# A filler chunk spread over an attention stage, or dense behind it, with the attention pipeline one item deeper

### What does this kernel compute?

```python
# first_block, the mixer
o_a = nsa_attention(...)      # 16 heads in 4 groups: a compressed, a selected and a window branch
o_b = mla_attention(...)      # 16 heads
mixed = (jax.nn.sigmoid(gate_a) * (o_a @ w_o_nsa[l])
         + jax.nn.sigmoid(gate_b) * (o_b @ w_o_mla[l]))
h = h + mixed @ w_out[l]
```

### What does the change do?

The filler units and all that served them are taken out: `fill`, `fill_plan`, `fill_ends`, `fill_out`, `fill_step`, `conv_half`, their semaphores, and the separate sigmoid `second_gate`. Chunk 0 of `gate_b` becomes a dense chunk (C_GB0) directly behind the attention stage, and the roundings o_rounded(2), o_rounded(3) and o_rest(2), o_rest(3) of the second branch's output run beside it. The values come four items behind the scores (DEPTH = 4), and the transposes stay two behind (MID = 2). `prob` and `probT` get a third buffer each; VectorE scales item m-1 before it copies item m-2 out; ScalarE copies probabilities out after the exponential of the newer item instead of before it. All later chunks move by one place, so the two `acc` tiles swap roles from there on.

```diff
+        prob3 = sb("prob3", [P, 2, CAUSAL], F32, B_AT + 5 * KB)
+        probT3 = sb("probT3", [P, 2, CAUSAL], F32, B_AT + 28 * KB)
+        p_of = lambda p: prob[:, p % 3 - 1] if p % 3 else prob3
+        pT_of = lambda p: probT[:, p % 3 - 1] if p % 3 else probT3
...
-        DEPTH = 3
+        MID, DEPTH = 2, 4
...
# sync: loads
-            for half in range(2):
-                for kt in range(0, KT, FILL_KT):
-                    group(win, O_GB + half * FILL_COLS, kt, FILL_KT, FILL_COLS)
+            chunks(win, O_GB, 0)
...
# tensor: attend
                     if ms[0] <= m - deep:
                         end_of(m - deep)
-                    if ms[0] <= m - deep + 1 <= ms[-1]:
-                        middle_of(m - deep + 1)
-                    fill(FILL.get(m, 0))
+                    if ms[0] <= m - MID <= ms[-1]:
+                        middle_of(m - MID)
...
# tensor: behind attend
+            chunk(ahi, alo)
             for half in range(2):
                 chunk(bhi, blo, 8, kt0=8 * half,
                       hook={j: lambda n=2 * half + j: pe.wait_ge(o_lo, n + 1) for j in range(2)})
-            pe.wait_ge(fill_free, 2)
...
# scalar: attend
+                back = MID
                 for m in range(calls[0][0], calls[0][-1] + 1 + back):
-                    fill_step(m)
                     if m - DEPTH in calls[0] and group_end(m - DEPTH):
                         o_out(m - DEPTH)
...
+                    if m in calls[0]:
+                        front_of(m)
+                    probs_of(m - back)
...
# scalar: behind attend
             o_out(calls[0][-1])
-            conv(1)
-            w.n["used"] += 4
-            o_rounded(2)
-            o_rounded(3)
-            fill_out(1)
+            block_of(4, {1: lambda: o_rounded(2), 2: lambda: o_rounded(3)},
+                     ev=lambda: take(lambda t: gb0[:, t, :], ACT.Sigmoid, R_X))
...
# vector: attend
-                for m in range(ms[0], ms[-1] + 1 + deep):
+                for m in range(ms[0], ms[-1] + 1 + MID):
                     if m <= ms[-1]:
                         front_of(m)
-                    for step, k in ((middle_of, m - deep + 1), (scale_of, m - 1)):
+                    for step, k in ((scale_of, m - 1), (middle_of, m - MID)):
                         if k in ms:
                             step(k)
...
# vector: behind attend
-            conv(1)
-            w.n["used"] += 4
-            o_rest(2)
-            o_rest(3)
+            block_of(4, {1: lambda: o_rest(2), 2: lambda: o_rest(3)})
```

More of the change, by code:

```diff
@@ L321, in build @@
         rtmp2 = nc.alloc_sbuf_tensor_at("rtmp2", [P, 4, HEADS * ROPE // 2], F32, offset=base + B_AT + 28 * KB)
-        pc_s = nc.alloc_sbuf_tensor_at("pc_s", [P, TT, HPG, NC], F32, offset=base + B_AT + 4 * KB)
-        pc = nc.alloc_sbuf_tensor_at("pc", [P, TT, HPG, 32], F32, offset=base + B_AT + 5 * KB)
-        pcT = nc.alloc_sbuf_tensor_at("pcT", [P, TT, P], F32, offset=base + B_AT + 6 * KB)
+        pc_s = sc("pc_s", [TT, HPG, NC])
+        pc = nc.alloc_sbuf_tensor_at("pc", [P, TT, HPG, 32], F32, offset=base + B_AT + 4 * KB)
+        pcT = nc.alloc_sbuf_tensor_at("pcT", [P, TT, P], F32, offset=base + B_AT + 31 * KB)
         grows = nc.alloc_sbuf_tensor_at("grows", [P, P], F32, offset=base + P_AT + 4 * KB)
@@ L381, in build @@
         gate_sig, out_ready, z_rstd = sem("gate_sig"), sem("out_ready"), sem("z_rstd")
-        fill_free, gate_b0 = sem("fill_free"), sem("gate_b0")
-        mm_half, w_hi_half = sem("mm_half"), sem("w_hi_half")
+        mm_half = sem("mm_half")
         xa_front, xa_prep, xa_max, xa_exp, xa_pt, xa_pts, xa_ptv, xa_v, xa_pv, xa_o = map(sem, (
@@ L410, in bank @@
         def bank(m):
-            return (fronts(m) - fronts(calls[0][0]) + C_MIX) % 2
+            return (fronts(m) - fronts(calls[0][0]) + C_GB0) % 2
         def released(m):
@@ L422, in build @@
         C_QKV, C_GA0, C_UQ, C_UK, C_UV = 0, 9, 10, 13, 15
[L423 to L427, removed]
+        C_GB0, C_MIX, C_OUT, C_KX, C_QX, C_XO = 17, 18, 32, 36, 37, 38
+        C_FF, C_IN2, C_O2, C_GUD, C_PLE, C_PG = 42, 74, 88, 92, 126, 130
+        G_XV, FILL_KT, FILL_COLS = 111, 8, 256
         ga0 = qkv[:, :, O_CQ:O_CQ + COLS]
         gb0 = qkv[:, :, O_KC:O_KC + COLS]
[L431 to L441, removed]
         def group_of(it):
@@ L455, in group_end @@
             return it["kind"] == "attn" and it["pair"] == 1 and it["br"] in (0, 2)
[L457 to L467, removed]
+        xa, xb = acc[C_QX % 2], acc[1 - C_QX % 2]
         def fronts(m):
             return sum(it["kind"] != "cmp" for it in items[:m + 1])
-        DEPTH = 3
+        MID, DEPTH = 2, 4
         def taken_by(eng, c):
@@ L862, in value_of @@
                 return vm[:, t, hd * DV:(hd + 1) * DV]
[L864 to L872, removed]
             def unit(u, g0, into, act_hi, act_lo):
@@ L961, in middle_of @@
                                 last = nc.tensor.transpose(tb[0][:, n * COLS + b * P:n * COLS + (b + 1) * P],
-                                                           prob[:, p % 2, n, b * P:(b + 1) * P], ident)
+                                                           p_of(p)[:, n, b * P:(b + 1) * P], ident)
                         last.then_inc(pt_done, 1)
@@ L996, in end_of @@
                                 last = nc.tensor.matmul(o[n * DV:(n + 1) * DV, tk * P:SEQ], value_of(it, hd, tk),
-                                                        probT[:, p % 2, n, 2 * tk * P:(2 + tk) * P],
+                                                        pT_of(p)[:, n, 2 * tk * P:(2 + tk) * P],
                                                         start=first and tk == 0, stop=it["br"] != 1 and tk == 1,
@@ L1091, in x_units @@
                 for u in range(x_done[0], x_done[0] + n):
-                    unit(u, G_XV, acc[1][:, u // KT * COLS:(u // KT + 1) * COLS], bhi, blo)
+                    unit(u, G_XV, xb[:, u // KT * COLS:(u // KT + 1) * COLS], bhi, blo)
                 x_done[0] += n
@@ L1110, in _ @@
             x_units(4)
-            x_scores(1, acc[0])
+            x_scores(1, xa)
             x_probs(0, tb[1])
@@ L1114, in _ @@
             x_probs(1, tb[0])
-            x_values(0, acc[0][:, 0:COLS])
+            x_values(0, xa[:, 0:COLS])
             x_units(10)
             x_turn_out(0)
-            x_values(1, acc[0][:, COLS:2 * COLS])
+            x_values(1, xa[:, COLS:2 * COLS])
             fresh()
@@ L1495, in _ @@
             two(2, lambda t: vm[:, t, col(0)], R_CKV)
[L1497 to L1523, removed]
             def o_out(m):
@@ L1543, in o_rounded, with front_of @@
                 last.then_inc(o_hi, 1)
+            def front_of(m):
+                it = items[m]
+                s = acc[bank(m)]
+                f = it.get("fam")
+                if it["kind"] == "prep":
+                    n = 2 * SEQ if (f, it["what"]) == ("nsa", "k") else 4 * SEQ
+                    d = DHEAD[f]
+                    scale = d ** -0.5 if it["what"] == "q" else 1.0
+                    k0 = 0
+                    if (f, it["what"]) == ("nsa", "k"):
+                        k0 = KS_AT
+                        if it["g"] == 0:
+                            act.wait_ge(cmp_end, 1)
+                        nc.scalar.activation(kT[0:d, it["slot"], KC_AT:KS_AT],
+                                             kccT[:, it["g"] * NC:(it["g"] + 1) * NC], ACT.Copy)
+                    act.wait_ge(front, fronts(m))
+                    nc.scalar.activation((qT if it["what"] == "q" else kT)[0:d, it["slot"], k0:k0 + n],
+                                         s[0:d, 0:n], ACT.Copy, scale=scale).then_inc(prep_done, 1)
+                elif it["kind"] == "cmp":
+                    act.wait_ge(cmp_sub, it["n"] + 1)
+                    nc.scalar.activation(pc_s[:, :, :, :], pc_s[:, :, :, :], ACT.Exp).then_inc(cmp_exp, 1)
+                elif it["kind"] == "attn":
+                    act.wait_ge(max_done, it["n"] + 1)
+                    p = it["p"]
+                    for n in range(2):
+                        for t in range(TT):
+                            bs = [b for b, (tq, _) in enumerate(BLOCKS[f]) if tq == t]
+                            at, end = bs[0] * P, (bs[-1] + 1) * P
+                            c0, c1 = score_cols(it, t)
+                            last = nc.scalar.activation(
+                                p_of(p)[:, n, at:end], s[:, n * COLS + c0:n * COLS + c1], ACT.Exp,
+                                bias=negmax[:, p % 2, n * TT + t:n * TT + t + 1],
+                                accum_out=sums[:, p % 4, n * TT + t:n * TT + t + 1])
+                    last.then_inc(exp_done, 1)
@@ L1545, in attend, with probs_of @@
+            def probs_of(m):
+                if m in calls[0] and items[m]["kind"] == "attn":
+                    f, p = items[m]["fam"], items[m]["p"]
+                    act.wait_ge(pt_done, items[m]["n"] + 1)
```

(54 more changed lines are left out.)

### Where does the old version spend its time?

The page is one execution under the profiler, slowest core; times in us unless marked ns, Lnnn a source line. Parts: engine busy times, 40 slices in busy tenths (PEclk is TensorE's granted clock), DMA queues, the critical chain, the costliest instruction groups (busy, mean ns, idle before and its releaser), DMA issues.

```text
span 2786.3 us, 30416 instructions
## 1 busy us (share of the span) xinstructions
PE 2771.9 (99%) x13185; PEld 2308.9 (83%) x13185; DVE 1496.8 (54%) x1215; ACT 1229.0 (44%) x1293; POOL 14.8 (1%) x28
## 2 busy tenths in 40 slices
PE   9999999999999999999999999999999999999999
PEld 7888778888888888888888888888888888888887
DVE  5455764455465445455455684665555455544555
ACT  5335664345554343343444544444433333333453
POOL 0000000000000000000000000000000000000000
PEclk9999999999999999999999999999999999999999
DMA  7745036555455565555556654545655555566555
GB/s 235 218 146 165 31 118 204 192 192 200 166 181 186 193 195 182 196 183 194 186 192 205 201 182 152 180 160 182 215 187 194 189 189 187 192 195 196 172 183 174
DMA packets 256437, 508.15 MB, mean 182 GB/s; under 512 B 8162, under 2 KB 18992, under 8 KB 255408
## 3 DMA queue, kind: packets, MB, share of 16 engines
q1 hardware_dynamic: 254112, 495.61, 54.2%
q0 software_dynamic: 2016, 10.36, 1.1%
q10 hardware_dynamic: 176, 0.23, 0.0%
HBM read 504.08 MB, written 2.10 MB: 182 GB/s over the span
## 4 chain that ended last, share of the span: by engine, by line
PE 98%; DVE 1%; ACT 1%; issue 0%; DVEq 0%; ACTq 0%
PE acc L679 30%; PE acc L680 30%; PE acc L684 30%; PE tb L665 2%; PE acc L945 1%; ACT prob L1588 1%; PE tb L996 0%; PE tb L961 0%; DVE negmax L2071 0%; PE acc L887 0%; PE acc L884 0%; PE acc L886 0%; PE tb L1163 0%; PE tb L809 0%; PE acc L924 0%; PE acc L897 0%
## 5 line engine op out<-in xcount | busy, mean ns | idle before, releaser
L1838 DVE TENSOR_TENSOR wlo<-raw,whi 128x2048 fp32r<-128x2048 f32 (+1 forms) x465 | 1063.9, 2289 | 862.1 <-ACT whi L1345 861.2
L1345 ACT ACTIVATE whi<-raw 128x2048 fp32r<-128x2048 f32 (+1 forms) x465 | 889.3, 1914 | 982.7 <-PE acc L684 777.1
L679 PE MATMUL acc<-whi,ahi 128*128 128x512 f32 (+1 forms) x1968 | 767.0, 391 | 0.4 <-DVE alo L1930 0.4
L680 PE MATMUL acc<-whi,alo 128*128 128x512 f32 (+1 forms) x1968 | 761.6, 388 | 0.0
L679 PE MATMUL acc<-whi,bhi 128*128 128x512 f32 x1528 | 596.8, 391 | 0.0
L680 PE MATMUL acc<-whi,blo 128*128 128x512 f32 x1528 | 594.6, 389 | 0.0
L684 PE MATMUL acc<-wlo,ahi 128*128 128x512 f32 (+1 forms) x1968 | 484.1, 387 | 0.0
L679 PEld LDWEIGHTS acc<-whi,ahi 128*128 128x128 f32 x1968 | 370.3, 188 | 75.1 <-DVE wlo L1927 0.9
L680 PEld LDWEIGHTS acc<-whi,alo 128*128 128x128 f32 x1968 | 370.4, 188 | 73.9
L684 PEld LDWEIGHTS acc<-wlo,ahi 128*128 128x128 f32 x1968 | 367.2, 188 | 75.4
L684 PE MATMUL acc<-wlo,bhi 128*128 128x512 f32 x1528 | 377.8, 389 | 0.0
(11 more groups left out here) (339 smaller groups left out, 1559.3 us busy)
## 6 DMA issues: line engine op xcount, KB each, us to landing
raw<-in_w_ff SPq DMA_DIRECT2D x128, 1024.0 KB, 5.2
raw<-in_w_in SPq DMA_DIRECT2D x119, 1024.0 KB, 5.1
raw<-in_w_gate SPq DMA_DIRECT2D x44, 1024.0 KB, 5.1
raw<-in_w_up SPq DMA_DIRECT2D x44, 1024.0 KB, 5.1
raw<-in_w_down SPq DMA_DIRECT2D x44, 1024.0 KB, 5.0
raw<-in_w_out SPq DMA_DIRECT2D x16, 1024.0 KB, 5.2
raw<-in_w_o SPq DMA_DIRECT2D x16, 1024.0 KB, 5.1
raw<-in_w_ple_gate SPq DMA_DIRECT2D x16, 1024.0 KB, 5.0
```

Source lines behind the costliest of these rows:

```text
L679: nc.tensor.matmul(out_(t), hi[:, kt, tt(t)], whi[:, slot, wc(k)], start=first and k == 0, stop=False)
L680: nc.tensor.matmul(out_(t), lo[:, kt, tt(t)], whi[:, slot, wc(k)], start=False, stop=False)
L1345: nc.scalar.activation(whi[:, g % SPLIT, 0:n_], raw[:, g % RAW, 0:n_], ACT.Copy).then_inc(w_hi, 1)
L1838: V.tensor_tensor(wlo[:, g % SPLIT, 0:n_], raw[:, g % RAW, 0:n_], whi[:, g % SPLIT, 0:n_].bitcast(F32), ALU.subtract).then_inc(w_lo, 1)
```

### What were the times without the change?

| | |
|---|---|
| median of 3 runs | 2789.37 us (2788.86 to 2789.41) |
| the profiled execution's own time | 2788.05 us |
| its span | 2786.3 us |
| TensorE busy | 2771.9 us (99%) |
| VectorE busy | 1496.8 us (54%) |
| ScalarE busy | 1229.0 us (44%) |
| granted TensorE clock, mean | 0.999 of full speed |
| chain that ended last, by engine | PE 98%, DVE 1%, ACT 1% |

### What was expected?

The prediction took TensorE to bound the attention stage as it does the rest. Adding 5.9 us of waits to 2789.4 us and taking off 0.9 us for the dense chunk gave 2794.4 us; 2794 predicted, 8 in 10 between 2786 and 2803 us.

### Faster or slower?

Change in run time: +0.85%.

| | before | after |
|---|---|---|
| median | 2789.37 us (2788.86 to 2789.41) | 2812.90 us (2810.13 to 2814.91) |
| ratio, with its 95% interval | | 1.0085 [1.0072, 1.0099] |
| span of the profiled execution | 2786.3 us | 2808.3 us |

The change made the kernel 23.5 us slower. The page of the kernel after: its span, TensorE's row, and the chain by engine.

A forecast was written before the change was run, and what follows sets the result against it.

The forecast's parts named there:

- TensorE bounds the stage, and its own attention work is 92 us: Attention stage, about 266 to 387.8 us: TensorE is the limit; 121.5 us less 23.0 filler and 6.6 waits leaves 92 us.
- The work moved is the same to about 1 us: TensorE: 23.0 us of filler leaves the stage, a 22.1 us dense chunk follows it; about 1 us in the change's favour.
- The waits rise from 6.6 us to about 12.5 us: TensorE's waits in the attention stage: 6 to 7 us behind late steps, 1 to 2 at the start, 4 to 5 at the end.
- the sum: Whole kernel's forecast time: 2789.4 + 5.9 - 0.9 = 2794.4 us.
- How the waits were sized: In 40 us from 310 us, without filler and conversions: TensorE 30.3 us, VectorE 28.0 us, over 90% of TensorE's load.
- The deeper order takes away the 3.0 us of waits on the copy: Attention stage: values four items behind instead of three remove 3.0 us of copy waits, but not those behind compression chains and exponentials.
- The rival, that the extra depth covers VectorE's chains: Attention stage: waits stay at 6 us, the dense chunk's 1 us remains, about 2788 us; given no chance of its own.
- the small loss that was forecast: Whole kernel: 2794 us predicted after the change; slower by over 0.2% given 0.42.
- no change beyond 0.2%: Whole kernel: time within 0.2% of before, given 0.50, against 0.08 for faster and 0.42 for slower.

### Why was the prediction wrong?

The main cause of the 23.5 us: TensorE didn't set the pace of the attention stage once the filler was gone, so most of the filler's 23 us had been free. Behind the stage the same chunk costs its 22 us in full. With the filler taken out and the old order kept, the kernel took 2807.73 us, 18.7 us more than before, because the stage became only 3.9 us shorter. The new order is the rest: with the filler kept and only the order changed, the kernel took 2793.69 us, 4.7 us more than before. Together they are why the stage ended at 388.09 us without the filler and at 387.85 us with it. The free time was also measured the other way round: with 20.8 us of dummy matmuls put into the changed kernel where the filler had stood, it took 2810.63 us in place of 2812.90. With twice as many it took 2825.45 us, so about 27 us of the stage were free.

Point by point:

- *TensorE bounds the stage, and its own attention work is 92 us.* The 92 us were about right: with ScalarE's order put back TensorE was busy for 99.3 of 126 us, of which 2 us were the dense chunk and about 1.6 us came from a clock of 0.91 between 272 and 290 us. That TensorE bounds the stage held only with the filler in it: it was busy for 119.25 of 126 us because the filler gave it something to do in the gaps. Waits of 6.6 us didn't mean that only 6.6 us were free.
- *The work moved is the same to about 1 us, 23.0 us of filler against 22.1 us of dense chunk.* This fits: with the stage ending 0.2 us later, about 22 us of dense chunk account for the difference of the spans, 22.0 us.
- *The waits rise from 6.6 us to about 12.5 us, 6 to 7 of them inside the stage, 1 to 2 at its start and 4 to 5 at its end.* This is the step that failed. TensorE's waits were 20.7 us and its idle time 21.3 us of 126: 3.7 us at the start (264 to 272 us), 14.6 us inside and 3.0 us at the end (370 to 390 us). So the end was overrated, and the inside was more than twice what was forecast. On top, TensorE's work in the stage took about 8.5 us longer at the lower clock, which the sum didn't have at all. Together they fill the 23 us that the filler left behind.
- *How the waits were sized.* They were sized by load: VectorE at 28.0 of TensorE's 30.3 us. After the change VectorE was busy for 13.8 us of 20, close to the 14.0 that this sizing had, so the load was right and said nothing of the waits. The waits come from steps on three engines that follow one another. The largest gaps are at the compression items, where VectorE's six small operations hold back the next maximum, and with it the exponential and the copy. With the four compression items left out, the time fell by 17.9 us (the profiled stage by 15.4 us), of which about 5 us were TensorE's own work. The other part is the round trip of a score bank, read from the chain between 357 and 372 us and not tried alone: masks and scores take 1.7 us, the maximum 1.0, the exponential 1.7, 4.58 us from one write of the bank to the next. That it sets the pace everywhere is ruled out by the 17.9 us, for then only about 5 us would have gone. How the 14.0 us of waits that were left divide between the round trip and the order of work on VectorE and ScalarE wasn't tried.
- *The deeper order takes away the 3.0 us of waits on the copy.* It did, and made new ones: with the filler kept and only the order changed, the kernel took 2793.69 us, 4.7 us more than before. Compression transposes waited 4.9 us for ScalarE's copy, which now stands behind the newer exponential. With ScalarE's order alone put back in the changed kernel the time was 2810.67 us, not to be told apart from the changed kernel's, and TensorE's idle time grew from 21.3 to 26.7 us. So no single part of the new order was shown to carry its price.
- *The rival, that the extra depth covers VectorE's chains.* It didn't happen: every run with the extra depth in it was slower than the kernel before, the one with the filler kept too.

The sign of the small loss that was forecast was right, and its size was off by a factor of five: 4.6 us forecast, 23.5 us measured, with no change beyond 0.2% held the likeliest.

The half-speed clock isn't the main cause, though it is in the trace. With the dummy matmuls the clock was 1.00 over the stage, and with ScalarE's order put back 0.99, against 0.93 in the changed kernel, and both took its time within the interval. In the second of them 5.4 us less busy time stood against 5.4 us more idle time, so most of the slower work lay in time that TensorE would have waited. No run changed the clock alone, and the changed kernel's three executions differ by 4.8 us with the longer ones at the lower clock, so a share of a few us is left open.

The Trainium skill, Perfetto Trace Analysis, section Optimization Strategy, says that where the most-contended engine changes over time, "performance may be improved by interleaving those regimes". The kernel before did this, and the run with the filler taken out alone puts its worth at 18.7 us here.

### What carries over to other kernels?

An engine that is 95% busy with filler in a stage isn't thereby the stage's limit. Before filler is moved out, look at the stage without it: take from the chain the round trip from one write of a buffer to the next, and the work that stands ahead of a step in another engine's order, and compare them with the engine's own work in that time. Here no engine was full without the filler, and yet TensorE waited for 21 of 126 us. If in doubt, put dummy work of the same length where the filler stood; what it adds to the time, and what doubling it adds, measures how much of the stage is free.

### What did the runs show of the hardware?

The granted clock fell to 0.50 after some of TensorE's gaps, and was still there when TensorE was busy again. In the changed kernel TensorE was idle for more than half of 300 to 304 us, and the stretch from 304 to 306 us was at 0.50, which is 1.2 of 2.4 GHz. Not every gap did this: with ScalarE's order put back TensorE idled for 26.7 us of the stage, more than in any other run, and the mean clock was 0.99. With the old order and no filler, the clock fell behind the waits at the stage's end and the dense chunk's first matmuls came one every 0.43 us in place of 0.23 us, for about 4 us; there it did cost time, some 1.8 us. The Trainium skill, TensorE: Matmul & The Clock Gate, section "Wait — 56ns, not 53.3ns?", gives 426.7 ns from start to start for 512 columns with the array cold, and 215.7 ns warm; the first agrees with the 0.43 us, and this kernel's dense matmuls (eight take 1.81 us on the chain, 0.226 us each) are some 5% above the second. With the dummy matmuls at the filler's places the clock was at 1.00 throughout the stage, though TensorE still idled for 9.9 us of it.
